# Constant products ahead of x's transposes, low parts of w_in by VectorE alone, repeated bias products around the routing, and a last pair of its own

## The diff under test

- Head: six products of constants on TensorE (`spin`) before and after the transpose of the channel constants. The weights of dt are loaded by SyncE ahead of w_in; the dt products take x as the stationary operand, chunk by chunk as its transposes are ready, so that the result needs no transposes. x's high parts are made in four pieces, before block 0 of w_in is split.
- w_in: VectorE makes the whole low part of each of the 22 blocks; for w_out's eight GpSimd still makes its half.
- w_out: the sums of squares move two rows into the fourth block, and the order of two VectorE and three GpSimd pieces around them changes.
- Routing: `bias` products whose result the next one overwrites are repeated.
- The last pair: no gathers or bias products for an item after it, its last gate/up chunks in two column parts, its last down chunks in three, the squares of the final norm by quarters as the additions end, token tile 0 scaled by ScalarE and tile 1 by one fused operation of VectorE.

```diff
+        def pool_parts(b):
+            return b - LAST + 1
+        def dve_cols(b):
+            return slice(0, 1024) if b >= LAST else slice(0, 2048)
...
@@ sync
+            sp.dma_start(wdt, w_in[:, C_DT:C_DT + HEADS].rearrange("(k p) n -> p k n", p=P))\
+                .then_inc(wdt_loaded, 16)
...
                     sp.wait_ge(lo_dve, b - WSLOTS + 1)
-                    sp.wait_ge(lo_pool, b - WSLOTS + 1)
...
                 for half in range(2):
+                    for c in range(2 * CHUNKS - 6, 2 * CHUNKS - 4):
...
+                        cols = slice(half * 1024, half * 1024 + 1024)
+                        sp.dma_start(ring[:, slot, :].rearrange("p (k n) -> p k n", k=2)[:, :, cols], src[:, :, cols])\
+                            .then_inc(ring_full[slot] if half else last_upper, 16)
...
+                for part_, (rows_, cols) in enumerate(((slice(0, 4), slice(0, 512)), (slice(0, 2), slice(512, 1024)),
+                                                       (slice(2, 4), slice(512, 1024)))):
                     for c in range(2 * CHUNKS - 2, 2 * CHUNKS):
...
+                            .then_inc((last_left, last_middle, ring_full[slot])[part_], 16)
@@ gpsimd
-            for b in range(4):
-                split_lo(b % WSLOTS, 2 * b + 2)
...
-            with pool.Fori(2, B_TURNS) as q:
-                for b in range(8, 12):
-                    split_lo(b % WSLOTS, q * 8 + (2 * b + 2))
-                sc_squares(q)
+            sc_squares(2)
+            for b in (LAST, LAST + 1):
+                split_lo(b)
+            sc_squares(3)
...
+            def final_root(rnd):
+                final.turn(rnd, 4)
+                for t in range(TT):
+                    r = rstd[:, t:t + 1]
+                    pool.wait_ge(last_sq, rnd * 4 + (3 + t))
+                    final.step(pool.tensor_tensor(r, sumsq2[:, 2 * t:2 * t + 1], sumsq2[:, 2 * t + 1:2 * t + 2],
+                                                  ALU.add))
+                    final.step(pool.tensor_scalar(r, r, 1.0 / D, EPS, ALU.mult, ALU.add))
+                    pool.tensor_tensor(r, r, power[:, 0:1], ALU.pow).then_inc(last_rstd, 1)
@@ scalar
-            split_hi(0)
+            def xg_hi_part(n):
+                if n < 3:
+                    act.wait_ge(xT_dve, n + 1)
+                else:
+                    act.wait_ge(xT_act, 2)
+                act.activation(xg[:, n // 2, 0, 2 * (n % 2):2 * (n % 2) + 2, :], xnT[:, 2 * n:2 * n + 2, :], ACT.Copy)\
+                    .then_inc(xhi_ready, 1)
+            xg_hi_part(0)
+            xg_hi_part(1)
             act.wait_ge(chan_ready, 1)
             for k in range(KD - 2, KD):
...
+            xg_hi_part(2)
+            xg_hi_part(3)
+            split_hi(0)
             split_hi(1)
...
+                for n in range(4):
+                    half, t = divmod(n, 2)
+                    act.wait_ge(moe_added, rnd * 4 + (n + 1))
+                    act.activation(squares[n], h[:, t, half * 512:half * 512 + 512], ACT.Square,
+                                   accum_out=sumsq2[:, 2 * t + half:2 * t + half + 1]).then_inc(last_sq, 1)
+                act.wait_ge(last_rstd, rnd * 2 + 1)
+                act.wait_ge(weighted_ready, rnd + 1)
+                act.activation(weighted[0], weighted[0], ACT.Copy, scale=rstd[:, 0:1]).then_inc(out_ready[0], 1)
@@ vector
             def split_lo(b):
-                dve.wait_ge(hi_ready, 2 * b + 1)
-                dve.tensor_tensor(wlo[:, b % 2, 0:1024], wblk[:, b % WSLOTS, 0:1024],
-                                  whi[:, b % 2, 0:1024].bitcast(F32), ALU.subtract).then_inc(lo_dve, 1)
+                cols = dve_cols(b)
+                dve.wait_ge(hi_ready, 2 * b + cols.stop // 1024)
+                dve.tensor_tensor(wlo[:, b % 2, cols], wblk[:, b % WSLOTS, cols],
+                                  whi[:, b % 2, cols].bitcast(F32), ALU.subtract).then_inc(lo_dve, 1)
...
+                dve.wait_ge(last_rstd, rnd * 2 + 2)
+                dve.scalar_tensor_tensor(out=weighted[1], in0=h[:, 1, :], scalar=rstd[:, 1:2],
+                                         in1=final_row, op0=ALU.mult, op1=ALU.mult).then_inc(out_ready[1], 1)
@@ tensor
+            def spin(n, bank):
+                for _ in range(n):
+                    pe.matmul(ps[:, bank, 0:T], ones[:, :], iota[:, :], start=True, stop=True)
+            spin(3, 1)
             pe.wait_ge(rows_loaded, 16 * ROW_LOADS)
...
+            spin(3, 1)
...
             for k in range(KD):
-                mm = pe.matmul(ps[0:HEADS, 4, 0:T], wdt[:, k, :], xnT[:, k, :],
-                               start=(k == 0), stop=(k == KD - 1))
+                if k % 2 == 0 and k < 6:
+                    pe.wait_ge(xT_dve, k // 2 + 1)
+                elif k == 6:
+                    pe.wait_ge(xT_act, 2)
+                for t in range(TT):
+                    mm = pe.matmul(ps[:, 2 + t, 0:HEADS], xnT[:, k, t * P:t * P + P], wdt[:, k, :],
+                                   start=(k == 0), stop=(k == KD - 1))
...
+                        if (i, r) == (3, 2):
+                            square_sums()
...
-            bias(0, (2,))
+            bias(0, (2,) * 3)
             hT_half(1, 1)
-            bias(0, (3,), None)
+            bias(0, (3,) * 3, None)
             logits(1, (1,)).then_inc(logit_ps, 1)
-            bias(0, (0,))
+            bias(0, (0,) * 6)
...
+                bias(g0, (1,) * 3, None)
             gather(g0, 0)
-                bias(g0, (1,), 1)
+                bias(g0, (1,) * 4, 1)
...
-                gather(g + 1, 0)
-                gather(g + 1, 1)
-
-                for n in range(2):
+                if last_of is None:
+                    gather(g + 1, 0)
+                    gather(g + 1, 1)
+                else:
+                    pe.wait_ge(selg_ready, i + 1)
+
+                for n in (0, 1) if last_of is None else (0, 1) * 3:
                     pe.matmul(ps[:, 6 + n, :], sele[0:2 * E, :], bdn_parts[0:2 * E, n * 512:n * 512 + 512], start=True,
                               stop=False, skip_group_check=True)
```

More of the change, by code:

```diff
@@ L245, in hybrid_layer @@
         weighted = (work[:, 0:1024], hid)
+        squares = (gate[:, 0:512], gate[:, 512:1024], work[:, 12288:12800], work[:, 12800:13312])
         final_row = work[:, 6144:7168]
@@ L387, in hybrid_layer @@
         last_rstd = sem("last_rstd")
+        pool_final = sem("pool_final")
         weighted_ready = sem("weighted_ready")
-        out_ready = sem("out_ready")
+        out_ready = [sem(f"out_ready{t}") for t in range(TT)]
         CONSTS = 7
@@ L521, in load_pass @@
                 t = PAIRS // 2 - 1
-                for c in range(RING + 1, 2 * CHUNKS - 2):
+                for c in range(RING + 1, 2 * CHUNKS - 6):
                     sp.wait_ge(chunk_done, done + (t * 2 * CHUNKS + c - RING + 1))
@@ L529, in load_pass @@
                         sp.wait_ge(chunk_done, done + (t * 2 * CHUNKS + c - RING + 1))
[L530 to L533, removed]
+                        src = w_down[PAIRS * 2 - 2 + c % 2, 512:1024, :].rearrange("(p k) n -> p k n", p=P)
+                        sp.dma_start(ring[:, slot, :].rearrange("p (k n) -> p k n", k=4)[:, rows_, cols],
+                                     src[:, rows_, cols])\
+                            .then_inc((last_left, last_middle, ring_full[slot])[part_], 16)
             for i in range(6):
@@ L669, in _ @@
             for b in range(LAST + 2, BLOCKS):
-                split_lo(b % WSLOTS, 2 * b + 2)
-                if b > LAST + 2:
+                split_lo(b)
+                if b > LAST + 2 and b != LAST + 4:
                     bias_lo(b - LAST - 3)
-                if b == LAST + 3:
+                if b == LAST + 4:
                     pool.wait_ge(ms_ready, 2)
@@ L686, in _ @@
             pool.dma_start(final_row, final_norm_w.partition_broadcast(P)).then_inc(final_row_loaded, 16)
-            for t in range(TT):
-                pool.wait_ge(last_sq, t + 1)
-                root(rstd[:, t:t + 1], sumsq[:, t:t + 1], 1, 1.0 / D).then_inc(last_rstd, 1)
+            final = Chain(pool, pool_final)
+            def final_root(rnd):
[7 more added lines that the diff above has]
+                    pool.tensor_tensor(r, r, power[:, 0:1], ALU.pow).then_inc(last_rstd, 1)
+            pool.wait_ge(route_ready, 1)
+            more = flag_set(pool)
+            final_root(0)
+            with pool.If(more):
+                for rnd in range(1, ROUNDS):
+                    final_root(rnd)
         @block.scalar
@@ L886, in expert_pass @@
             def expert_pass(rnd):
+                if not isinstance(rnd, int):
+                    act.wait_ge(out_ready[0], rnd)
                 with act.Fori(0, PAIRS) as p:
-                    item(rnd * PAIRS + p, rnd * (PAIRS + 1) + p)
+                    item(rnd * PAIRS + p, rnd * PAIRS + p)
+                for n in range(4):
[6 more added lines that the diff above has]
```

(72 more changed lines are left out.)

140 lines of the change are left out of this document (48 added, 92 removed).

## What the kernel has to compute

```python
# h = h + W_out(concat[SSD(n), ShortConv(n)]), n = RMSNorm(h);  h = h + MoE(RMSNorm(h));  out = RMSNorm(h)
def mixer_block(xn, w_in, ...):
    proj = xn @ w_in                               # 1024 x 5648
    z, xbc, dt_raw, g_b, g_c, u = jnp.split(proj, PROJ_SPLITS, axis=-1)
    xbc = silu(causal_depthwise_conv(xbc, ssd_conv_w) + ssd_conv_b)
    dt = softplus(dt_raw + dt_bias)
    ...                                            # scan, gates, two group norms
    return jnp.concatenate([y_ssd, y_sc], axis=-1) @ w_out
def moe_block(xn, w_router, b_router, w_gate_up, b_gate_up, w_down, b_down):
    ...                                            # top 4 of 32 experts for each token, softmax gates
    gu = xb @ w_gate_up[e] + b_gate_up[e]          # 1024 x 2048 for each expert
    gate, up = jnp.minimum(gu[:, :FF], 7.0), jnp.clip(gu[:, FF:], -7.0, 7.0)
    hid = (up + 1.0) * (gate * sigmoid(1.702 * gate))
    out = (hid @ w_down[e] + b_down[e]) * g[:, None]
```

## Where the time went without the edit

| | us |
|---|---|
| median of three runs | 1164.06 |
| the profiled execution's own time | 1162.29 |
| its span | 1160.60 |
| busy: TensorE, its weight loads, VectorE, ScalarE, GpSimd | 1073.8, 536.4, 365.2, 200.0, 113.5 |
| mean DMA rate over the span | 380 GB/s |
| 16 records of the dt products (L1331), from 14.56 | 3.61 |
| first w_in product (L1343) | 18.17 |
| one of the 48 products of a w_in block, in the chain | 0.12 |
| one conv tap (L988), the product after it (L1002), in the chain | 0.48, 0.69 |
| first w_out product (L1491) | 160.24 |
| first expert product (L1591) | 224.11 |
| granted clock, 220 to 225 | 0.50 |
| the last item's gather of its last parts (L1576, x8), from 1131.96 | 0.94 |
| last addition to h (L1269), from 1150.68 | 0.70 |
| last scaling (L1307), from 1156.71 | 0.75 |

### One profiled run, no edit

How to read it: one execution, slowest core, us unless ns; L and a number is a source line. 1 busy time by engine, 2 the same in 40 slices (tenths; PEclk the granted TensorE clock), 3 DMA queues, 4 the chain that set the end, 5 groups by cost and what they waited for, 6 DMA issues and landing times.

```text
span 1160.6 us, 13704 instructions
## 1 busy us (share of the span) xinstructions
PE 1073.8 (93%) x5487; PEld 536.4 (46%) x5487; DVE 365.2 (31%) x561; ACT 200.0 (17%) x283; POOL 113.5 (10%) x81
## 2 busy tenths in 40 slices
PE   6999999899999999989898989989998989898986
PEld 5999987543434343434343434343434343334332
DVE  5998896321212121212121212121212121212122
ACT  4536454301000000000000000000000000000001
POOL 3445557100000000000000000000000000000000
PEclk9999999899999999999999998999999999899989
DMA  9665579789999999999999999999999999999992
GB/s 273 222 215 182 156 298 393 274 313 385 426 430 425 431 426 428 429 427 430 427 430 429 428 429 427 430 427 430 429 427 430 427 430 427 430 428 427 428 424 91
DMA packets 57696, 441.49 MB, mean 380 GB/s; under 512 B 6464, under 2 KB 29116, under 8 KB 31996
## 3 DMA queue, kind: packets, MB, share of 16 engines
q1 hardware_dynamic: 54572, 436.80, 91.3%
q0 software_dynamic: 464, 3.69, 0.8%
q10 hardware_dynamic: 2624, 0.50, 0.3%
HBM read 439.90 MB, written 1.06 MB: 380 GB/s over the span
## 4 chain that ended last, share of the span: by engine, by line
PE 54%; DMA 34%; DVE 6%; issue 3%; ACT 1%; POOL 1%; SPq 1%; DVEq 0%; POOLq 0%; ACTq 0%
PE ps L1591 35%; DMA ring<-in_w_gate_up 33%; PE ps L1576 6%; PE ps L1658 2%; PE ps L1350 1%; DVE wlo L937 1%; PE ps L1343 1%; PE ps L1344 1%; PE ps L1491 1%; PE ps L1495 1%; PE ps L1492 1%; PE ps L1697 1%; PE ps L1652 1%; DVE work L988 1%; DMA ring<-in_w_in 1%
## 5 line engine op out<-in xcount | busy, mean ns | idle before, releaser
L1591 PE MATMUL ps<-ring,work 128*64 128x512 f32 x3040 | 696.6, 610 | 58.0 <-DMA ring<-in_w_gate_up 51.6
L1591 PEld LDWEIGHTS ps<-ring,work 128*64 128x64 f32 x3040 | 225.5, 140 | 502.2 <-issue 485.3
L1248 DVE TENSOR_SCALAR work<-ps 128x512 f32<-128x512 f32 x32 | 22.1, 692 | 435.2 <-PE ps L1591 434.6
L1269 DVE TENSOR_TENSOR work<-work,ps 128x512 f32<-128x512 f32 x64 | 44.0, 688 | 238.3 <-PE ps L1697 238.3
L869 ACT ACTIVATE work<-work 128x512 f32<-128x512 f32 x32 | 20.2, 631 | 538.9 <-DVE work L1248 537.3
L598 POOL TENSOR_SCALAR small<-small 128x1 f32<-128x1 f32 x6 | 2.1, 354 | 904.2 <-ACT work L899 901.5
L1343 PE MATMUL ps<-xg,whi 128*128 128x256 f32 x352 | 87.3, 286 | 0.5 <-ACT whi L711 0.5
L609 POOL TENSOR_TENSOR wlo<-work,whi 128x1024 fp32r<-128x1024 f32 x30 | 79.8, 2661 | 76.2 <-ACT whi L711 76.1
L1344 PE MATMUL ps<-xg,whi 128*128 128x256 f32 x352 | 86.3, 283 | 0.0
L1576 PEld LDWEIGHTS ps<-work 128*128 128x128 f32 x544 | 67.7, 198 | 15.5 <-issue 15.5
L1576 PE MATMUL ps<-work 128*128 128x128 f32 x544 | 72.6, 287 | 0.7 <-DVE work L1222 0.7
(11 more groups left out here) (207 smaller groups left out, 623.4 us busy)
## 6 DMA issues: line engine op xcount, KB each, us to landing
ring<-in_w_gate_up SPq DMA_DIRECT2D x125, 2048.0 KB, 26.8
ring<-in_w_down SPq DMA_DIRECT2D x59, 2048.0 KB, 26.8
work<-in_w_in SPq DMA_DIRECT2D x22, 1024.0 KB, 5.4
ring<-in_w_down SPq DMA_DIRECT2D x10, 1024.0 KB, 8.5
work<-in_w_out SPq DMA_DIRECT2D x8, 1024.0 KB, 5.0
ring<-acum_scratch POOLq DMA_DIRECT2D x1, 2048.0 KB, 7.4
work<-in_w_gate_up SPq DMA_DIRECT2D x1, 2048.0 KB, 16.9
ring<-in_w_gate_up SPq DMA_DIRECT2D x2, 1024.0 KB, 6.7
```

The lines of the kernel that those rows point to most:

```text
L1269: ins = dve.tensor_tensor(h[:, t, cols], h[:, t, cols], ps[:, ADD_BANKS[n], :], ALU.add)
L1591: mm = pe.matmul(ps[a * 64:a * 64 + 64, bank, :], lhs[:, a * 64:a * 64 + 64], w[a], start=first, stop=last, skip_group_check=True)
```

## Expected

The stream of expert weights (DMA full at 428 GB/s) was taken to set the end, leaving gains only in tail and head: 9 + 4 = 13 us, so 1151 us, 8 in 10 between 1144 and 1157.5.

## Measured

The edit hardly moved the run time (-0.28%).

The changed kernel takes 1161.61 us (median of 20 runs, 1154.75 to 1164.88), the kernel before 1164.10 (20 runs, 1161.09 to 1167.88). The ratio is 0.9972 with a 95% interval of 0.9961 to 0.9983: faster by some 3 us, where 13 were forecast. The profiled execution took 1161.15 us, its span is 1159.4 us. The profiled execution of the kernel before took 1162.29 us, 1.8 us under its median, so the two traces lie closer together than the medians do.

The account below looks back on a forecast made before the run.

Parts of the forecast that it names:

- the last pair: Tail after the last expert weights: less waiting, no gathers for a missing pair, shorter closing norm; about 9 us gained.
- VectorE alone: w_in: VectorE takes GpSimd's half; first six blocks need about 6.0 us against TensorE's 5.76, costing 1 to 2 us.
- The gate columns ahead: Last gate/up pair: gate columns delivered first remove TensorE's wait and the slow part of its products, about 3.9 us.
- the first wait: Tail: TensorE waits 2.07 us for the last gate/up pair, expected to go with gate columns first.
- The gathers: Tail: gathers for a nonexistent pair (3.02 and 0.94 us) go; hidden values still pass VectorE and transposes, leaving 2.1 us gained.
- The closing norm: End of the kernel: squares by quarters and one fused multiply cut the norm from 9.9 us to 7.
- the waits around w_out: Head, around the w_out products: waits shrink, so work moves up by about 1 to 2 us.
- Clock: First expert step takes 8.74 us instead of 6.94 at clock 0.50; repeated bias products should return about 2 us.
- The term for one block: w_in: VectorE's subtractions for a block need 2.44 us undisturbed, half a microsecond more than before.
- The rival of the prediction: VectorE limits all 22 blocks, stalling TensorE 1 us each: 22 us against 13, ending at 1173 us; slower given 0.03.
- The start: Start of the kernel: the w_in products begin earlier by less than 1 us.
- The head's terms: Ahead of the expert stage: clock, start and w_out gains less VectorE's cost, put at 4 us net.

## Looking back

### Why the prediction was wrong

The prediction had 1151 us: 9 us from the last pair, 4 from all that lies ahead of the expert stage. It was right that the change makes the kernel faster and that the steady expert stage is untouched (428 GB/s from 280 to 1100 us in both traces). The gain was about 3 us. Kernels that hold only some of the parts of the change, each timed beside the kernel before, divide it like this:

| part of the change | forecast, us | from the ratios, us |
|---|---|---|
| last pair and closing norm | 9 gained | 2.1 gained, give or take 1.9 |
| order of the pieces around w_out's fourth block | 1 to 2 gained | 4.3 lost, give or take 2.6 |
| repeated bias products | 2 gained | 0.7 gained, give or take 3.6 |
| start (constant products, dt, x's parts) | under 1 gained | 5.6 gained, give or take 2.8 |
| w_in's low parts by VectorE alone | 1 to 2 lost | 0.8 lost, give or take 3.4 |

The last column is worked out from the ratios, with their 95% intervals, of five pairs of kernels that lead step by step from the kernel before to the changed one, so it adds up to the 3 us by construction and proves nothing by its sum.

**The main cause: the last pair was sized at 9 us and gave 2.1** (alone in the kernel before: ratio 0.9982, interval 0.9966 to 0.9998). This is the largest error and the step that failed.
- The gate columns ahead: 3.9 us forecast, about 1 seen. Two kernels that differ in these loads alone reached the last gate and up products at the same time (1105.0 us). With the columns ahead TensorE needed 15.67 us for the last two steps and 19.80 with whole chunks, so it did save 4.1. But the down weights behind them in the stream came no earlier. TensorE waited 1.63 us for them where it had not waited, and its 64 records then took 15.37 us instead of 13.88, at a granted clock of 0.50 from 1126 to 1128 us and 0.70 in the two us after. That gave back 3.1. The times of the two kernels say the same, less sharply: 1157.55 and 1158.25 us. The forecast counted the first wait and put nothing for the next one. The narrow parts also moved at 385 to 388 instead of 426 GB/s.
- The gathers: 2.1 us forecast, and this term was right. From the last gate and up product to the first down product it took 6.0 us before and 4.0 in the kernel with the last pair but whole chunks, where no wait stands in between.
- The closing norm: 2.9 us forecast, 0.9 seen. From the last addition to the end it took 9.0 us (1150.42 to 1159.4) against 9.9. The roots on GpSimd take 1.9 us for the first tile and 0.9 for the second, one after the other, and the fused multiply 1.28 us. The arithmetic itself ends 1.7 us sooner after the last addition, but from the last scaling to the end it is 3.9 us instead of 3.1.

**The second step that failed: "the waits around w_out" would give 1 to 2 us.** They cost about 4. The changed kernel with nothing but the sums of squares, and VectorE's and GpSimd's pieces around them, put back in the order of before took 1157.2 us against 1161.6 (ratios to before 0.9935, interval 0.9915 to 0.9954, and 0.9972, interval 0.9961 to 0.9983). The same edit in a kernel without the repeated products gave 2.7 us, with intervals that overlap. VectorE's low part for the fourth w_out block is ready only at 176.9 us. In the old order the 1.47 us of squares fill that wait; in the new one TensorE idles 2.31 us and does 1.23 us of squares later. Of the 3.2 us that w_out starts earlier, nothing is left at its last block (197.19 us against 197.20), and the first expert product comes 3.6 us later. With the old order put back, 1.65 us is left there (195.55). Of the difference between these two kernels, 1.2 us stands at the end of the fourth block already (185.59 against 184.41), about the squares' own time; the squares and the other pieces were not tried apart.

**Clock: the repeated products were to give back 2 us, as the first expert step was to take 6.94 us instead of 8.74. It took 9.43, and in the times they gave nothing that can be measured** (1161.6 with and 1160.3 without, a loss of 0.9 us by the ratios, give or take 2.2; 1157.2 with and 1157.55 without, in the old order of w_out). The windows of the kernel after, in the routing:

```profile
220.00:240.00 20.00, 19.23 (x71) 9.81 (x69) 3.86 (x15) 1.60 (x2) 0.00 (x0) 0.69 0.73 274
```

and of the kernel before:

```profile
220.00:240.00 20.00, 17.98 (x78) 8.65 (x80) 3.35 (x13) 0.46 (x1) 0.00 (x0) 0.81 0.76 284
```

TensorE was busier and the granted clock lower. It had already fallen to half at 212 us, after w_out products that started within 0.02 us of those before from 197 us on. The repeated products themselves then ran in part at half clock, up to 0.5 us each, and the gather and the first expert product stood behind them. That this costs the 2.7 us by which the first expert product moved in a pair of traces is not borne out by the times.

**VectorE alone: 1 to 2 us of cost forecast; none seen, though the times alone could hide it** (1157.55 us alone, 1156.7 with GpSimd's half back, intervals that overlap). The term for one block was right (2.32 us for 2048 columns, 2.44 forecast). What failed was the comparison with TensorE's 5.76 us a block, from which the cost was to come. From 23 to 80 us, which the first six blocks lie in, TensorE is busy 57.00 of 57 us in the trace after and 55.09 in the one before, and VectorE 50.24 against 52.70: VectorE held TensorE up before the change and no longer after it. VectorE's other operations got faster: a 2048-wide subtraction beside GpSimd took 3.97 us, without it 2.29, and w_in ended 2.5 us earlier. The rival of the prediction, VectorE as the limit of all 22 blocks, did not occur: it idles 13 us in all before its subtractions.

**The start: less than 1 us forecast, and here times and traces disagree.** The kernel that has GpSimd's half, w_out's order and single bias products as before differs from the one with the last pair alone only in the start: the constant products, the dt products without transposes, the earlier dt load, and x's parts in pieces. It took 1156.7 us, ratio 0.9934 (0.9917 to 0.9952), against 0.9982 (0.9966 to 0.9998): 5.6 us. In their traces w_out starts 3.0 us earlier and 3.5 come later, 1.5 of them in w_out and 1.0 in the first expert step (8.82 us against 9.81), in both with a lower granted clock in the slower one. But the kernel before has the same head as the slower one, and against its trace the lead is 1.1 us at the start of w_out and 1.0 at the first expert product. Whether the start's work or the moments at which the clock fell bring the 5.6 us is open. Constant products did not keep the clock up: in the changed kernel the first w_in product comes 2.0 us earlier (16.07 against 18.10), but it and those behind it run at a granted clock of 0.50, and at the end of the first block nothing is left of the lead.

**A slip in the sum.** The head's terms, 2 for the clock, less than 1 for the start and 1 to 2 for w_out, less 1 to 2 for VectorE, come to about 3; the 4 us of the prediction are their upper end. This is 1 us of the 10 that are missing.

### What to carry to other kernels

Work that is short and has to be done anyway is worth most in a wait: before moving it to save its own 1.5 us, ask what the engine does in its place. Time saved on an engine that a saturated stream feeds is worth only what the next landing allows (here 1.0 of 4.1 us), so a tail is sized from the landing of each later chunk and not from the first wait alone. And one trace on each side does not size a head whose clock moves: here traces of the same head code lay 3.5 us apart.

### What the runs showed of the hardware

- TensorE's pace at the start moves from run to run. The same 16 records of dt products took 3.61 us in the kernel before and 5.49 in the kernel with the last pair alone, whose head is the same code. The granted clock of the profile reads 1.00 in both stretches, so only the durations show it. The Trainium skill, "TensorE: Matmul & The Clock Gate", Part 1, says that where the clock is released varies from run to run, as it depends on where in a free-running window the first product lands. The pair of durations fits that in kind. The chain of waits, first of the kernel before, then of the one with the last pair alone:

```profile
14.56 3.61 PE ps L1331 x16
```

```profile
14.61 5.49 PE ps L1395 x16
```

- A busy TensorE did not keep the full clock here. From 212 to 232 us TensorE was busy without a gap in the trace after, and the granted clock was at half (1.2 GHz) for two stretches, from about 212.1 to 215.5 and from about 218.9 to 232.5. Before, with gaps, it was one stretch, from about 217.2 to 227.5. The changed kernel also shows half clock from about 14.1 to 20.9 us, after constant products, x's transposes and dt products of 16 columns. No run here shows what sets the moment. The windows of the kernel after, then of the kernel before:

```profile
209.00:212.00 3.00, 3.00 (x26) 2.97 (x26) 1.96 (x7) 0.61 (x2) 0.00 (x0) 1.00 0.02 5
212.00:215.00 3.00, 3.00 (x8) 1.94 (x7) 1.61 (x7) 0.00 (x0) 0.00 (x0) 0.51 0.00 0
216.00:218.00 2.00, 2.00 (x14) 1.46 (x12) 0.00 (x0) 1.48 (x2) 0.91 (x3) 1.00 0.92 360
219.00:232.00 13.00, 13.00 (x37) 7.12 (x38) 4.06 (x18) 2.50 (x4) 0.00 (x0) 0.50 0.83 340
```

```profile
218.00:227.00 9.00, 7.20 (x23) 4.54 (x25) 3.55 (x15) 2.43 (x4) 0.00 (x0) 0.50 1.00 402
```

- VectorE is slower beside GpSimd: a VectorE subtraction of 128x2048 on two operands in SBUF took 3,966 ns (mean of two) in the kernel before, with GpSimd's subtractions beside it, and 2,292 in the changed one, where GpSimd was idle. The Trainium skill, "SBUF — State Buffer", Terms, says that the two share a pair of ports which one instruction holds to its end while the other waits. The row agrees in kind.
- Parts of DMA rows 2 KB long moved at 385 to 388 GB/s with all engines full, whole rows at 426.
